# A hybrid decoder layer on eight cores: the bias table kept four times in HBM, the result written by two queues, the down projection in 256-column products

## The chip, the cores and the metric

The kernel runs on the 8 cores of one Trainium2 chip. Each core computes the output of 64 of the 512 positions. The metric is the device time in microseconds (us) of the slowest core; the cores exchange nothing. In the profile PE is TensorE (PEld its weight loads), DVE is VectorE, ACT ScalarE, POOL GpSimd and SP SyncE; SPq, ACTq and POOLq are the DMA queues that these issue to.

## The reference

One decoder layer over 512 positions of width 1024, in float32:

```
mod = silu(c) @ w_ada + b_ada                      # six vectors of 1024
h   = rmsnorm(x, g_mix) * (1 + sc_m) + sh_m
qa, ka, va, qb, kc, vc, ksl, vsl, kwn, vwn, gl = split(h @ w_in)
o_a = moba_attention(rmsnorm(qa), rmsnorm(ka), va)            # 8 heads
o_b = nsa_attention(rmsnorm(qb), compressed(kc, vc), selected(ksl, vsl), window(kwn, vwn), sigmoid(gl))
x   = x + gt_m * (concat(o_a, o_b) @ w_out)
h   = rmsnorm(x, g_ffn) * (1 + sc_f) + sh_f
gate, up = split(h @ w_gu)                         # 2816 each
out = x + gt_f * ((silu(gate) * up) @ w_down)
```

To every logit but those of the compressed keys a bias is added that depends on the head and on the distance between query and key: `tab[head, bucket(distance)]`. Beyond a distance of 128 the bucket is always the last one.

## The kernel before

**Stages.** Every core loads all of x, transposed and rotated so that its own 64 positions come last, and projects keys and values of all positions, in three phases of eight slabs of weights (slab `w`, one for each 128 of the 1024 input channels). Each slab is split into a rounded part (`whi`, made by ScalarE in `w_high`) and the remainder (`wlo`, VectorE in `w_low`), and TensorE multiplies in three passes. Between the slabs TensorE does smaller work: the early modulation in phase 1 (`rows`, `columns`), queries and gates and the key transposes (`turn_keys`) in phase 2, and in phase 3 the compression of keys and values (`hidden`). Twelve attention turns follow, then the output projection, the second norm, and the FFN: three steps of gate and up, then the down projection over 22 blocks of hidden channels (`N_HID`).

**Late modulation.** Four of the six modulation vectors are needed late. Their weights come in 32 pieces of 512 KB (`ada_l`, function `late`), and VectorE adds piece after piece into `acc_l` (L728 for the first of each eight, L731 for the rest), which raises the semaphore `s_lc`. From piece 8 on SyncE waits for `s_lc` before it issues a piece.

**Loads.** SyncE issues nearly all loads in one order written out by hand; a wait in that order holds up all behind it. In phase 3's stretch the order is: for each of four, piece 16 + j (waits for `s_lc` of 13 + j) and slab 20 + j (waits for a `wlo`); then for each of four, a slab of `w_out` and piece 20 + j (waits for `s_lc` of 17 + j). GpSimd issues the first nine FFN slabs, and the moves of `Kst` and `near`.

**The bias table.** `bvd` in HBM holds, for each of four groups of heads, 256 distances of four heads, 16 B a distance. TensorE and VectorE make it in SBUF (`bvs`, 4 partitions) at the start, and ScalarE's queue writes it. `near_in(q)` reads it back skewed: partition t of 64 gets 192 distances (3072 B) from distance t on, so neighbouring rows start 16 B apart and overlap. ScalarE's `bias_fill(q)` spreads `near` into `biasa` and `biasb`. `near_in(0)` follows the `Kst` moves; `near_in(1)` waits until `bias_fill(0)` is done. The second wait for the write is ScalarE's, ahead of the key copy that overwrites `bvs`.

**Query blocks.** `qbd` holds the queries as block diagonals. TensorE transposes them into a PSUM bank behind the last slab of phase 2 (`q_transposes`), and VectorE scales them into place in eight steps (L820), two for each of four variants. `hidden(0)`, which overwrites that bank, waits for `s_qbd`. Ahead of it in TensorE's order are the four product groups of slab 16, of which the third and fourth wait for banks that ScalarE's `phase2_out(0)` and `(1)` empty. Behind the eight steps VectorE's order has the sums of squares (`k_sums`), for which ScalarE waits in `phase2_out(2)`.

**The end.** The down projection accumulates in one bank, two halves of 64 partitions by 512 columns. After the last product VectorE multiplies by the gate and adds x, in two column halves c, and SyncE writes each half's two parts a.

Of the kernel before, what the change touches and what calls it, by code (L numbers as in the profile page):

```python
# [26 lines left out]
P = 128  # L27
# [44 lines left out]
def view(ap, dims, off=0):  # L72

    return bass.AP(ap.tensor, ap.offset + off, [list(ap.ap[0])] + dims)


def layer(nc, xT, xo, cols, shc, oneh, rel, off, gain, ada_e, ada_l, wkv1, wkv2, wq, w1, wo, gu0, gu1, dn,
          wgl, w2, out):

    bvd = nc.dram_tensor("bias_by_distance", (4, BVW, 4), F32, kind="Internal").ap()  # L80

    with ExitStack() as top:
        def sb(name, shape, dt=F32, ctx=top):
# [173 lines left out]
        T_BANK = [ps[5], ps[4]]  # L257
        NSA_BANK, MOBA_BANK = ps[0], ps[1]
        O_BANK = MOBA_BANK
        ph_w = lambda w: PH_W[w // KD]  # L260

        def f_slot(f):
            kind, i = order_f[f % NS]
            return rings[kind][:, i, :]
# [44 lines left out]
        def split_free(w):  # L309

            return w - 1 if w < KD else KD - 1 if w == KD else KD if w < KD + 3 else w - 2

        @block.sync
        def _(sp):
            for i in range(4):
                sp.dma_start(xs[:, 2 * i:2 * i + 2, :], xT[i]).then_inc(s_x[i], 16)
                if i == 0:
                    sp.dma_start(par[:, :], cols).then_inc(s_par, 16)

            def late(h):  # L320
                if h >= 8:

                    sp.wait_ge(s_lc, h - 7 if h < 12 else h - 3)
                sp.dma_start(late_slot(h), ada_l[h]).then_inc(late_sem(h)[0], 16)
                if h % KD == 5 and h < 3 * KD:
                    sp.wait_ge(s_lc, KD * (h // KD) + 1)
                    offset(h // KD + 1)

            def keyval(w):
                if KD <= w < KD + 2:  # L330

                    sp.wait_ge(s_bvp, 1)
                elif w >= 4:
                    sp.wait_ge(s_wlo, raw_free(w))
                sp.dma_start(raw_slot(w), wkv1[w] if w < KD else wkv2[w - KD]).then_inc(raw_sem(w)[0], 16)

            def mainw(j):
                if j >= 4:
                    sp.wait_ge(s_used, j - 3)
                src = ada_e[j] if j < I_Q else wq[j - I_Q] if j < I_C else w1[j - I_C] if j < I_O else wo[j - I_O]  # L340
                sp.dma_start(main[:, main_slot(j), :], src).then_inc(s_m[main_slot(j)], 16)

            def offset(v):
                sp.dma_start(offs[0:1, :], off[v:v + 1, :]).then_inc(s_off, 16)

            mainw(0)
            sp.dma_start(shp[:, :], shc).then_inc(s_shc, 16)
            keyval(0)
            mainw(1)
            keyval(1)  # L350
            sp.wait_ge(s_init, 1)
            offset(0)
            for kk in range(2, 4):
                mainw(kk)
                keyval(kk)
            late(0)
            for kk in range(4, KD):
                mainw(kk)
                late(kk - 3)
                keyval(kk)  # L360
            for h in range(5, 8):
                late(h)
            for j in range(4):
                mainw(I_Q + j)
                keyval(KD + 2 * j)
                keyval(KD + 2 * j + 1)
                late(8 + j)
            for j in range(4):
                mainw(I_C + j)
                late(12 + j)  # L370
                keyval(2 * KD + j)
            for j in range(4):
                late(16 + j)
                keyval(2 * KD + 4 + j)
            for j in range(4):
                mainw(I_O + j)
                late(20 + j)
            for h in range(24, 28):
                late(h)

            def ffn(f):
                kind, i = order_f[f % NS]
                if f >= NS:
                    sp.wait_ge(s_fu, f - NS + 1)
                elif kind == "n":
                    sp.wait_ge(s_pvB, 1)
                elif kind == "w":
                    sp.wait_ge(s_used, I_O + 1 + i)
                else:
                    sp.wait_ge(s_lc, 30 + 2 * i)  # L390
                if f < N_F - 1:
                    sp.dma_start(f_slot(f)[:, 0:f_width(f)], f_src(f)).then_inc(f_sem(f)[0], 16)
                else:
                    for i, s_ in enumerate((f_sem(f)[0], s_last)):
                        sp.dma_start(f_slot(f)[:, D * i:D * i + D], f_src(f)[:, D * i:D * i + D]).then_inc(s_, 16)

            for h in range(28, 32):
                late(h)
            for f in range(9, N_F):
                ffn(f)  # L400
            for c in range(2):
                sp.wait_ge(s_yo, c + 1)
                for a in range(2):
                    c_ = HALF * a + 256 * c
                    sp.dma_start(out[:, c_:c_ + 256], yo[64 * a:64 * a + 64, 1, 256 * c:256 * c + 256]
                                 ).then_inc(s_out, 16)
            sp.wait_ge(s_out, 64)

        @block.gpsimd
        def _(pool):  # L410
# [6 lines left out]
            def near_in(q):  # L417

                for a in range(2):
                    pool.dma_start(near[64 * a:64 * a + 64, :, :],  # L420
                                   bass.AP(bvd.tensor, (2 * a + q) * 4 * BVW, [[4, TOK], [1, 4 * NEAR]])
                                   ).then_inc(s_nin, 16)

            pool.wait_ge(s_ev1, 2)
            for g in range(2):
                for r in range(2):
                    pool.dma_start(Kst[64 * r:64 * r + 64, g, :, :], kcE[64 * g:64 * g + 64, r, :, :]
                                   ).then_inc(s_kstin, 16)
            pool.wait_ge(s_bvd, 16)
            near_in(0)  # L430
            pool.wait_ge(s_kstin, 64)
            for kv in range(2):
# [17 lines left out]
        def _(act):  # L450
# [26 lines left out]
            act.wait_ge(s_rsp, 1)  # L477
            nc.scalar.activation(rsb[:, :], ps[3][:, :], ACT.Copy).then_inc(s_rsb, 1)

            act.wait_ge(s_bvs, 1)  # L480
            act.dma_start(bvd, bvs).then_inc(s_bvd, 16)
            act.dma_start(wglS[:, :, :], wgl).then_inc(s_gl, 16)
            act.dma_start(w2S[:, :, :, :], w2).then_inc(s_w2, 16)
            for kk in range(KD):
# [38 lines left out]
            def kT_out(j):  # L523
                act.wait_ge(s_kT, j + 1)
                if j == 2:

                    act.wait_ge(s_bvd, 16)
                nc.scalar.activation(KT(j), MISC[:, :], ACT.Copy).then_inc(s_kTe, 1)

            def bias_fill(q):  # L530
# [38 lines left out]
            def phase2_out(t):  # L569
                if t < 3:  # L570
                    act.wait_ge(s_pp, 6 + t)
                else:
                    act.wait_ge(s_pw, 2 * KD)
                if t == 0:

                    act.wait_ge(s_kT, 4)
                keys_out(t, P2_BANK[t], 256, 4 + t).then_inc(s_ksq, 1)
                nc.scalar.activation(VB[:, t, :], P2_BANK[t][:, 256:512], ACT.Copy).then_inc(s_ev2, 1)

            for t in range(4):  # L580
                phase2_out(t)
# [74 lines left out]
            for s, w in enumerate(FSTEP):  # L656
                act.wait_ge(s_fu, KD * (s + 1))
                if s >= 2:
# [3 lines left out]
                n = w // P  # L662
                nc.scalar.activation(actT[:, 8 * s:8 * s + 2 * n, :].rearrange("p i t -> p (i t)"),
                                     ps[5 + s % 2][:, 0:n * P], ACT.Copy).then_inc(s_aTe, 1)

        @block.vector
        def _(dve):
# [147 lines left out]
            dve.wait_ge(s_gvd, 1)  # L815
            dve.wait_ge(s_init, 2)
            for v in range(4):
                for a in range(2):
                    r = slice(64 * a, 64 * a + 64)
                    i = nc.vector.tensor_scalar(qbd[r, v, :, 64 * a:64 * a + 64],  # L820
                                                view(MISC[r, 0 if v == 0 else 64:512], [[P, 4], [1, TOK]]),
                                                gv[r, v:v + 1], None, ALU.mult)
            i.then_inc(s_qbd, 1)


# [131 lines left out]
                   ).then_inc(s_act, 1)  # L957
            mod_late(V_GTF, MISC)
            dve.wait_ge(s_modl, 4)
            dve.wait_ge(s_y, 1)  # L960
            for c in range(2):
                c_ = slice(256 * c, 256 * c + 256)
                TT(yo[:, 0, c_], ps[0][:, c_], modl(V_GTF)[:, c_], ALU.mult).then_inc(s_yg, 1)  # L963
                dve.wait_ge(s_yg, c + 1)
                TT(yo[:, 1, c_], yo[:, 0, c_], x1[:, c_], ALU.add).then_inc(s_yo, 1)

        @block.tensor
        def _(pe):
# [182 lines left out]
            def hidden(j):  # L1151
                if j == 0:
                    pe.wait_ge(s_R, 4)
                    pe.wait_ge(s_qbd, 1)
                pe.wait_ge(s_m[main_slot(I_C + j)], main_count(I_C + j))
                for c4 in range(4):
                    c = 4 * j + c4
# [133 lines left out]
            for i in range(N_HID):  # L1291
# [4 lines left out]
                    pe.wait_ge(s_last, 16)  # L1296
                if i % 8 == 0:
                    pe.wait_ge(s_aTe, i // 8 + 1)
                for a in range(2):
                    c = D * (i % 2) + HALF * a  # L1300
                    mm = MM(ps[0][64 * a:64 * a + 64, :], actT[:, i, :], f_slot(f)[:, c:c + HALF],  # L1301
                            start=(i == 0), stop=(i == N_HID - 1))
                if i == 7:
                    act_transposes(2)
                if i == N_HID - 1:
                    mm.then_inc(s_y, 1)
                elif i % 2:
                    mm.then_inc(s_fu, 1)


# [106 lines left out]
```

## Time and profile before

| | |
|---|---|
| median of 2 runs | 273.94 us (273.59 to 274.29) |
| the profiled execution: time | 273.65 us |
| its span on the slowest core (core 6) | 271.7 us |
| spans of the eight cores | 268.2 to 271.7 us |
| TensorE, VectorE, ScalarE, GpSimd busy | 84%, 46%, 32%, 7% of the span |
| moved by the DMA engines | 84.66 MB, 312 GB/s |

The span runs from the first to the last instruction of a core; 2 us of the time lie around it. All rows are of core 6. The DMA share is the mean busy share of the core's 16 DMA engines. In a timeline a row is: start, duration, engine, line, instruction, what it writes and reads, its count, and in brackets the idle time before it and what ended it; several instructions may be merged into one row.

### The profile page before, as it was taken

To read this page: it belongs to the slowest core of one execution; us is meant where nothing else is said; L and a number is where in the kernel's file an instruction comes from. 1 tells how busy PE (TensorE), PEld (TensorE's weight loads), DVE (VectorE), ACT (ScalarE), POOL (GpSimd) and SP (SyncE) were. 2 spreads that over 40 slices of the span, in tenths; PEclk is the share of its full clock that TensorE was granted. 3 is DMA by queue.
4 is the path that set the end of the run, shared out by engine and by line. 5 is a ranking of instruction groups with operands and counts; after the bars stand their busy time and mean duration, and the time that the engine had idled before them with its cause. 6 is when DMAs were issued, how large, how long until landed. Compare 5 with 4: busy or idle time off the path is not lost.

```text
span 271.7 us, 3147 instructions; the slowest of 8 cores (268.2 to 271.7 us)
## 1 busy us (share of the span) xinstructions
PE 228.9 (84%) x1192; PEld 130.2 (48%) x1192; DVE 124.0 (46%) x227; ACT 86.6 (32%) x170; POOL 18.4 (7%) x30
## 2 busy tenths in 40 slices
PE   3288879999999999799999397796599999987662
PEld 1066657668765687566876254442223334422110
DVE  0737077767473849538848339842720101010002
ACT  5524122423831285358257215542300100000000
POOL 5000000000408000000022002000000000000000
PEclk9997979999999999999999959999779999999999
DMA  7999999999999999989999999999999999999971
GB/s 183 301 332 318 336 315 346 339 332 316 323 274 347 314 332 284 305 298 282 256 324 306 345 341 335 349 344 353 332 350 292 331 340 353 330 350 343 349 224 39
DMA packets 18390, 84.66 MB, mean 312 GB/s; under 512 B 2335, under 2 KB 3008, under 8 KB 12488
## 3 DMA queue, kind: packets, MB, share of 16 engines
q1 hardware_dynamic: 16024, 72.90, 81.9%
q0 software_dynamic: 1680, 10.77, 12.4%
q10 hardware_dynamic: 672, 0.81, 1.1%
q8 instruction: 9, 0.15, 0.2%
q14 instruction: 5, 0.04, 0.0%
HBM read 83.64 MB, written 0.28 MB: 309 GB/s over the span
## 4 chain that ended last, share of the span: by engine, by line
PE 45%; DMA 36%; DVE 8%; SPq 3%; issue 3%; ACT 3%; DVEq 0%
DMA ring_a<-ada_l_dram 16%; PE ps L1282 13%; DMA main<-dn_dram 12%; PE ps L1017 12%; DMA wraw<-wkv_dram 8%; PE ps L1038 3%; PE ps L1028 3%; PE ps L1212 3%; DVE acc_l L731 2%; PE ps L978 2%; PE ps L1116 1%; DVE acc_l L728 1%; PE ps L1301 1%; PE ps L1127 1%; PE ps L1089 1%
## 5 line engine op out<-in xcount | busy, mean ns | idle before, releaser
L1017 PE MATMUL ps<-whi,hhi 128*128 128x512 f32 x96 | 40.4, 421 | 0.0
L1017 PE MATMUL ps<-whi,hlo 128*128 128x512 f32 x96 | 38.1, 397 | 0.0
L1017 PE MATMUL ps<-wlo,hhi 128*128 128x512 f32 x96 | 38.0, 396 | 0.0
L731 DVE SCALAR_TENSOR_TENSOR acc_l<-ring_a,silc,acc_l 128x1024 f32<-128x1024 f32 x24 | 30.7, 1280 | 6.2 <-DMA ring_a<-ada_l_dram 5.6
L474 ACT ACTIVATE whi<-wraw 128x512 fp32r<-128x512 f32 (+1 forms) x20 | 14.3, 715 | 32.8 <-PE ps L1017 18.8
L713 DVE TENSOR_TENSOR wlo<-wraw,whi 128x512 fp32r<-128x512 f32 (+1 forms) x20 | 16.2, 810 | 16.5 <-ACT whi L474 11.2
L1017 PEld LDWEIGHTS ps<-whi,hhi 128*128 128x128 f32 x96 | 18.4, 192 | 10.3 <-issue 6.2
L1017 PEld LDWEIGHTS ps<-whi,hlo 128*128 128x128 f32 x96 | 18.3, 191 | 4.2
L1017 PEld LDWEIGHTS ps<-wlo,hhi 128*128 128x128 f32 x96 | 18.5, 192 | 3.3
L956 DVE TENSOR_TENSOR actn<-ps,sil 128x512 f32<-128x512 f32 (+1 forms) x3 | 1.9, 647 | 38.2 <-ACT sil L660 38.2
L1282 PE MATMUL ps<-ringz,xof 128*64 128x512 f32 (+1 forms) x64 | 15.2, 632 | 0.7 <-ACT xof L653 0.7
L1098 PE MATMUL ps<-shp,L 128*128 128x128 f32 x48 | 7.9, 293 | 9.0 <-DVE L L890 5.6
L612 ACT ACTIVATE PT<-ps 128x512 f32<-128x512 f32 x12 | 7.1, 597 | 22.3 <-PE ps L1098 22.3
L1098 PEld LDWEIGHTS ps<-shp,L 128*128 128x128 f32 x48 | 5.7, 148 | 16.5 <-DVE L L890 7.9
L963 DVE TENSOR_TENSOR h<-ps,mod 128x256 f32<-128x256 f32 x2 | 0.8, 420 | 27.0 <-PE ps L1301 27.0
L978 PE MATMUL ps<-main,silc 128*32 128x256 f32 x128 | 9.5, 418 | 3.0 <-DVE sh L695 2.1
L1301 PE MATMUL ps<-main,actT 128*64 128x512 f32 x32 | 7.7, 605 | 4.6 <-DMA main<-dn_dram 4.6
L660 ACT ACTIVATE sil<-ps 128x512 f32<-128x512 f32 (+1 forms) x3 | 1.7, 562 | 30.4 <-PE ps L1282 30.4
L487 ACT ACTIVATE hhi<-buf,sh 128x512 fp32r<-128x512 f32 x8 | 5.8, 725 | 15.8 <-DVE buf L703 15.8
L1282 PEld LDWEIGHTS ps<-ringz,xof 128*64 128x64 f32 x64 | 5.0, 158 | 9.8 <-issue 8.7
L1159 PE MATMUL ps<-main,R 128*64 128x256 f32 x64 | 7.8, 385 | 1.6 <-issue 1.6
L1089 PE MATMUL ps<-KTb,qbd 128*128 128x512 f32 x16 | 8.9, 643 | 0.0
(183 smaller groups left out, 354.6 us busy)
## 6 DMA issues: line engine op xcount, KB each, us to landing
ring_a<-ada_l_dram SPq DMA_DIRECT2D x28, 512.0 KB, 18.1
main<-ada_e_dram SPq DMA_DIRECT2D x8, 1024.0 KB, 18.6
main<-wq_dram SPq DMA_DIRECT2D x4, 1024.0 KB, 23.1
main<-w_dram SPq DMA_DIRECT2D x4, 1024.0 KB, 20.0
main<-wo_dram SPq DMA_DIRECT2D x4, 1024.0 KB, 9.9
ringz<-gu_dram POOLq DMA_DIRECT2D x4, 1024.0 KB, 18.2
main<-gu_dram SPq DMA_DIRECT2D x4, 1024.0 KB, 20.2
main<-dn_dram SPq DMA_DIRECT2D x4, 1024.0 KB, 32.7
```

The lines of the kernel that those rows point to most:

```text
L474: nc.scalar.activation(split(0, w), raw_slot(w), ACT.Copy).then_inc(s_whi, 1)
L713: TT(split(1, w), raw_slot(w), split(0, w).bitcast(F32), ALU.subtract).then_inc(s_wlo, 1)
L731: ins = STT(acc_l[:, :], w_, s_, acc_l[:, :], ALU.mult, ALU.add)
L978: mm = MM(MISC[q:q + 32, 256:512], view(silc[:, k:k + 1], [[0, 32]]), main[:, main_slot(e), 256 * k:256 * k + 256], start=(k < 4), stop=(k ...
L1017: mm = MM(bank[:, :], H[h][:, kk, P * t:P * t + P], split(p, w)[:, c0:c0 + 512], start=(kk == 0 and i == 0), stop=(kk == KD - 1 and i == 2))
L1028: mm = MM(Q_BANK[64 * a:64 * a + 64, :], ho[:, kk, :], main[:, main_slot(I_Q + j), c:c + HALF], start=(kk == 0), stop=(kk == KD - 1))
L1038: mm = MM(ps[b][:, :], split(w, kk)[:, P * b:P * b + P], H[h][:, kk, :], start=(kk == 0 and i == 0), stop=(kk == KD - 1 and i == 2))
L1089: MM(S_BANK[t % 2][:, :], qbd[:, v, p, :], KT(k), start=True, stop=True).then_inc(s_S, 1)
L1098: mm = nc.tensor.transpose(T_BANK[t % 2][:, P * j:P * j + P], L[:, t % 4, P * j:P * j + P], ident)
L1212: mm = MM(O_BANK[64 * a:64 * a + 64, :], mixT[:, kk, :], main[:, main_slot(j), c:c + HALF], start=(kk == 0), stop=(kk == KD - 1))
L1282: mm = MM(ps[1 + 2 * (s % 2) + b][64 * a:64 * a + 64, 0:w], h2T[:, kk, :], f_slot(f)[:, c:c + w], start=(kk == 0), stop=(kk == KD - 1))
L1301: mm = MM(ps[0][64 * a:64 * a + 64, :], actT[:, i, :], f_slot(f)[:, c:c + HALF], start=(i == 0), stop=(i == N_HID - 1))
```

## The change

- The table in HBM gets four copies; copy c starts c distances (16 B each) later. Row t is read from copy t mod 4, so that every row begins at a multiple of 64 B. GpSimd writes the four copies in four transfers, as soon as `bvs` is there; ScalarE wrote the one before. The readers wait for four transfers.
- Partitions 64 to 127 of `qbd` are filled by ScalarE in four steps ahead of `phase2_out(0)`, partitions 0 to 63 by VectorE in four. `hidden(0)` waits for both.
- The down projection is done in products of 256 columns, with a bank of its own for each column half c. VectorE starts on half 0 when its bank is done.
- Part a = 0 of the result is written by SyncE's queue, part a = 1 by ScalarE's.

```diff
-    bvd = nc.dram_tensor("bias_by_distance", (4, BVW, 4), F32, kind="Internal").ap()
+    bvd = nc.dram_tensor("bias_by_distance", (4, 4, BVW, 4), F32, kind="Internal").ap()
...
+        Y_BANK = [ps[0], ps[3]]
...
+        def result(queue, a):
+            for c in range(2):
+                queue.wait_ge(s_yo, c + 1)
+                c_ = HALF * a + 256 * c
+                queue.dma_start(out[:, c_:c_ + 256], yo[64 * a:64 * a + 64, 1, 256 * c:256 * c + 256]
+                                ).then_inc(s_out, 16)
...
-            for c in range(2):
-                sp.wait_ge(s_yo, c + 1)
-                for a in range(2):
-                    ...
+            result(sp, 0)
             sp.wait_ge(s_out, 64)
...
                     pool.dma_start(near[64 * a:64 * a + 64, :, :],
-                                   bass.AP(bvd.tensor, (2 * a + q) * 4 * BVW, [[4, TOK], [1, 4 * NEAR]])
+                                   bass.AP(bvd.tensor, (2 * a + q) * 16 * BVW,
+                                           [[16, TOK // 4], [4 * BVW, 4], [1, 4 * NEAR]])
                                    ).then_inc(s_nin, 16)
+
+            pool.wait_ge(s_bvs, 1)
+            for c in range(4):
+                pool.dma_start(bvd[:, c, 0:BVW - c, :], bvs[:, c:BVW, :]).then_inc(s_bvd, 16)
...
-            pool.wait_ge(s_bvd, 16)
+            pool.wait_ge(s_bvd, 64)
...
-            act.wait_ge(s_bvs, 1)
-            act.dma_start(bvd, bvs).then_inc(s_bvd, 16)
...
-                    act.wait_ge(s_bvd, 16)
+                    act.wait_ge(s_bvd, 64)
...
+            act.wait_ge(s_qtp, 1)
+            act.wait_ge(s_gvd, 1)
+            act.wait_ge(s_init, 2)
+            for v in range(4):
+                i = nc.scalar.activation(qbd[64:P, v, :, 64:P],
+                                         view(MISC[64:P, 0 if v == 0 else 64:512], [[P, 4], [1, TOK]]),
+                                         ACT.Copy, scale=gv[64:P, v:v + 1])
+            i.then_inc(s_qbd, 1)
+
             for t in range(4):
                 phase2_out(t)
...
+            result(act, 1)
...
             for v in range(4):
-                for a in range(2):
-                    ...
+                i = nc.vector.tensor_scalar(qbd[0:64, v, :, 0:64],
+                                            view(MISC[0:64, 0 if v == 0 else 64:512], [[P, 4], [1, TOK]]),
+                                            gv[0:64, v:v + 1], None, ALU.mult)
             i.then_inc(s_qbd, 1)
...
-            dve.wait_ge(s_y, 1)
             for c in range(2):
                 c_ = slice(256 * c, 256 * c + 256)
-                TT(yo[:, 0, c_], ps[0][:, c_], modl(V_GTF)[:, c_], ALU.mult).then_inc(s_yg, 1)
+                dve.wait_ge(s_y, c + 1)
+                TT(yo[:, 0, c_], Y_BANK[c][:, 0:256], modl(V_GTF)[:, c_], ALU.mult).then_inc(s_yg, 1)
...
-                    pe.wait_ge(s_qbd, 1)
+                    pe.wait_ge(s_qbd, 2)
...
-                for a in range(2):
-                    c = D * (i % 2) + HALF * a
-                    mm = MM(ps[0][64 * a:64 * a + 64, :], actT[:, i, :], f_slot(f)[:, c:c + HALF],
-                            start=(i == 0), stop=(i == N_HID - 1))
+                for b in range(2):
+                    for a in range(2):
+                        c = D * (i % 2) + HALF * a + 256 * b
+                        mm = MM(Y_BANK[b][64 * a:64 * a + 64, 0:256], actT[:, i, :], f_slot(f)[:, c:c + 256],
+                                start=(i == 0), stop=(i == N_HID - 1))
+                    if i == N_HID - 1:
+                        mm.then_inc(s_y, 1)
```

## Rows read from the trace of the kernel before

**Rows 1.** The page: its first line and the totals of the DMA engines.

```profile
span 271.7 us, 3147 instructions; the slowest of 8 cores (268.2 to 271.7 us)
...
DMA packets 18390, 84.66 MB, mean 312 GB/s; under 512 B 2335, under 2 KB 3008, under 8 KB 12488
```

**Rows 2.** Windows of core 6: busy us by engine, clock, DMA share, GB/s.

```profile
104.00:106.00 2.00, 2.00 (x13) 1.67 (x12) 1.90 (x3) 1.79 (x6) 0.00 (x0) 1.00 1.18 357
106.00:110.00 4.00, 2.66 (x12) 1.84 (x10) 3.90 (x9) 0.76 (x3) 0.00 (x0) 1.00 0.94 182
110.00:116.00 6.00, 5.73 (x36) 4.07 (x38) 3.21 (x7) 2.12 (x6) 0.00 (x0) 1.00 0.99 336
128.00:130.00 2.00, 2.00 (x11) 1.63 (x10) 1.90 (x3) 0.54 (x2) 0.00 (x0) 1.00 0.59 182
130.00:142.00 12.00, 12.00 (x66) 9.50 (x65) 7.73 (x14) 5.23 (x9) 0.98 (x2) 1.00 0.99 300
180.00:262.00 82.00, 69.87 (x335) 24.17 (x331) 10.72 (x17) 9.38 (x18) 0.00 (x0) 0.96 1.00 335
```

**Rows 3.** Chain of waits; then timelines of SyncE, VectorE, TensorE.

```profile
97.57 20.90 DMA wraw<-wkv_dram
...
128.30 0.33 SPq L324 DMA_DIRECT2D ring_a<-ada_l_dram  x1
...
126.39 0.69 DVE L744 SCALAR_TENSOR_TENSOR rsb<-ps,gff 128x512 f32<-128x512 f32 x1
...
121.73 1.03 PE L1127 MATMUL ps<-acc_l,ones 128*64 128x512 f32 x4
```

**Rows 4.** DMA queues by packets, MB, share: 104:110, then 72:84 us.

```profile
q0 software_dynamic: 83, 0.39, 52.9%
q1 hardware_dynamic: 207, 1.03, 48.3%
...
q0 software_dynamic: 287, 0.93, 29.3%
```

**Rows 5.** DMA queues, 40 to 60 us.

```profile
q1 hardware_dynamic: 1576, 6.71, 98.3%
```

**Rows 6.** DMA totals, 84 to 90 us.

```profile
DMA packets 660, 2.37 MB, mean 395 GB/s; under 512 B 75, under 2 KB 75, under 8 KB 522
```

**Rows 7.** Timeline of GpSimd, then the chain of waits near its start.

```profile
69.76 2.22 POOL L427 DMA_DIRECT2D Kst<-kcE  x4 [65.73 <-ACT kcE L503]
...
9.96 23.79 DMA ring_a<-ada_l_dram
```

**Rows 8.** Timelines of VectorE, ScalarE and TensorE around the query blocks.

```profile
106.21 3.96 DVE L820 TENSOR_SCALAR qbd<-ps,gv 64x256 f32<-64x256 f32 x8
...
105.28 0.39 ACT L578 ACTIVATE VB<-ps 128x256 f32<-128x256 f32 x1
105.54 0.40 ACT L494 ACTIVATE buf<-ps 128x256 f32<-128x256 f32 x1
...
110.66 0.39 ACT L497 ACTIVATE VA<-ps 128x256 f32<-128x256 f32 x1 [3.90 <-DVE kstat L751]
...
110.27 1.95 PE L1159 MATMUL ps<-main,R 128*64 128x256 f32 x16 [1.61 <-issue]
```

**Rows 9.** Timelines of TensorE and of the end; a DMA issue group.

```profile
115.14 1.95 PE L1159 MATMUL ps<-main,R 128*64 128x256 f32 x16
...
264.45 1.89 PE L1301 MATMUL ps<-ring_a,actT 128*64 128x512 f32 x8
...
266.46 0.42 DVE L963 TENSOR_TENSOR h<-ps,mod 128x256 f32<-128x256 f32 x1 [27.01 <-PE ps L1301]
...
267.37 2.46 SPq L405 DMA_DIRECT2D out_dram<-h  x4
267.71 0.42 DVE L965 TENSOR_TENSOR h<-h,x 128x256 f32<-128x256 f32 x1
...
out_dram<-h SPq DMA_DIRECT2D x4, 64.0 KB, 2.1
```

More of the change, by code:

```diff
@@ L400, in _ @@
                 ffn(f)
-            for c in range(2):
-                sp.wait_ge(s_yo, c + 1)
-                for a in range(2):
-                    c_ = HALF * a + 256 * c
-                    sp.dma_start(out[:, c_:c_ + 256], yo[64 * a:64 * a + 64, 1, 256 * c:256 * c + 256]
-                                 ).then_inc(s_out, 16)
+            result(sp, 0)
             sp.wait_ge(s_out, 64)
@@ L817, in _ @@
             for v in range(4):
-                for a in range(2):
[L819 to L822, printed above, removed]
+                i = nc.vector.tensor_scalar(qbd[0:64, v, :, 0:64],
+                                            view(MISC[0:64, 0 if v == 0 else 64:512], [[P, 4], [1, TOK]]),
+                                            gv[0:64, v:v + 1], None, ALU.mult)
             i.then_inc(s_qbd, 1)
@@ L1298, in _ @@
                     pe.wait_ge(s_aTe, i // 8 + 1)
-                for a in range(2):
-                    c = D * (i % 2) + HALF * a
-                    mm = MM(ps[0][64 * a:64 * a + 64, :], actT[:, i, :], f_slot(f)[:, c:c + HALF],
-                            start=(i == 0), stop=(i == N_HID - 1))
+                for b in range(2):
[5 more added lines that the diff above has]
+                        mm.then_inc(s_y, 1)
                 if i == 7:
                     act_transposes(2)
-                if i == N_HID - 1:
-                    mm.then_inc(s_y, 1)
-                elif i % 2:
+                if i % 2 and i < N_HID - 1:
                     mm.then_inc(s_fu, 1)
```

## The prediction

> **What bounds the kernel now.** I read the span and the DMA totals of the page first: the core moves 84.66 MB in 271.7 us, a mean of 312 GB/s [rows 1]. The windows then show how full the sixteen DMA engines are: their share is 0.99 in 130 to 142 us and 1.00 in 180 to 262 us, but 0.59 in 128 to 130 us, and in 106 to 110 us the engines are at 0.94 and move only 182 GB/s, about half of the 336 and 357 GB/s on either side [rows 2]. So there are three places where time can be had: work that makes DMA engines slow, the hole at 128 us, and what follows the last load. A TensorE that waits elsewhere is worth nothing by itself.
>
> The chain of waits gives the order. A weight slab of the second projection is issued at 97.57 us and lands at 118.49 us; ScalarE then splits it and builds `biasb`, VectorE works through its list to the first step of the third late modulation (L728, right behind L744), and SyncE, which waits for exactly that step, issues the next load at 128.30 us [rows 3]. The queue had run dry just then. Behind this point the DMA engines never idle again until the end [rows 2], so the last load lands as much earlier as this issue does, provided the work behind it is the same. What follows the last slab is the tail.
>
> **The table in HBM: what the row reads cost.** `near_in` issues two transfers of 64 rows of 3072 B, once at 72 us and once at 101.5 us. The second pair shows best: queue q0 carries nothing else in 104 to 110 us. Its packets take 52.9% of 16 engines for 6 us, or 3.17 us of all engines, for 0.39 MB [rows 4]. In 40 to 60 us, where queue q1 loads slabs of 3072 B a row, among others, 6.71 MB take 98.3% of 20 us, so 0.393 MB would take 1.15 us [rows 5]. The excess is 2.0 us. The windows agree: 2 x 357 + 4 x 182 GB/s is 1.44 MB in 104 to 110 us, which at the 336 GB/s behind it would be 4.3 us, an excess of 1.7 us [rows 2]. Queue q1 keeps its rate beside it (1.03 MB in 48.3% of the same 6 us, 355 GB/s), so it is these reads that are slow, not the time.
>
> The first pair runs beside four transfers of `Kst` (0.54 MB, SBUF to SBUF). q0 takes 29.3% of 12 us, 3.52 us of all engines, for 0.93 MB [rows 4]; at the rate of rows 5 that is 2.73 us, excess 0.8 us. Its bounds are 0, if the stage's low rate is something else (the six microseconds after 84 us run at 395 GB/s and give part of it back [rows 6]), and 2.0 us, as for the second pair. I take 0.8.
>
> How much of this excess does a start at a multiple of 64 B remove? Nothing in the trace shows row reads of this table from other starts. The bounds are none and all. Three properties of the rows could be to blame: their length, their start at odd multiples of 16 B, and that 64 of them overlap within 4 KB. Length is excluded, since the slabs of rows 5 have rows of the same 3072 B. The change alters both others: starts go to multiples of 64 B, and the rows of one transfer lie in four copies, 16 KB in all. I take the full removal, 2.8 us, with 0 and 4.0 us as bounds; that the new layout is slower still is rival (D).
>
> The Trainium skill speaks against this. In "DMA: Bandwidth & Descriptors", section "How a descriptor splits into AXI transactions", a descriptor that does not start at a multiple of 256 B only fetches the unused bytes below its start as well. By that rule a row of 3072 B from a multiple of 16 B costs on average 120 B more, an estimate of 4%, and one from a multiple of 64 B still 96 B, so the reads would gain under 1% and the sum would be the tail alone. It does not account for the factor of 2.8 in rows 4 and 5.
>
> **Where the saving goes.** Both pairs lie ahead of the slab that lands at 118.49 us: the first in the backlog behind which it waits for 20.9 us [rows 3], the second within those. So it lands 2.8 us earlier, near 115.7 us. Everything else that could hold the chain is earlier: the packets of `near` are through by 110 us, ScalarE is free at 112.2 us, and the sum of the second late modulation, which TensorE reduces at 121.7 to 122.8 us, would be asked for at 126.4 - 2.8 = 123.6 us [rows 3]. That last one has 0.8 us to spare, so it would bind only beyond 3.6 us. SyncE's issue moves from 128.30 to 125.5 us. Next late are the issues from 132 us on, which follow TensorE's third phase: they hardly move, but there are some 5 us of transfers queued at 141 us (5.8 MB issued in 128.3 to 137 us, at 335 GB/s), so the engines should stay fed.
>
> **The write of the table.** Four transfers of 4 rows of up to 4 KB from GpSimd take the place of one from ScalarE. GpSimd sits idle from its fills until 69.8 us [rows 7], so its four issues cost it nothing, and `near_in` waits for them only at 72 us; ScalarE's third key copy, the other waiter, comes at 101 us. What is not hidden is 48 KB more in a saturated queue, 48 KB / 325 GB/s = 0.15 us. If only four engines carry it, 12 KB each at 21 GB/s is 0.6 us on those, and the load of `ring_a` that starts TensorE's long stage lands at 33.77 us [rows 7]. Bounds 0 to +0.6, taken +0.15. The cover is GpSimd's idleness; were it gone, four issues of 0.59 us as in rows 9 would delay `Kst` by 2.4 us.
>
> **`qbd` split between VectorE and ScalarE.** VectorE's eight steps take 3.96 us at 483 ns each; four remain, so it is 1.98 us earlier at the squares [rows 8]. ScalarE had stood 3.90 us for those squares, and TensorE 1.61 us before `hidden(0)` for `qbd` [rows 8]. ScalarE gets a new wait, for the query transposes (end 105.9 us), ahead of `phase2_out(0)`; behind it are queued all four `phase2_out`, and TensorE waits for the first two with its third and fourth product groups of phase 3. Four steps of 256 columns come at ScalarE's spacing of 0.26 us from PSUM [rows 8], 1.1 us in all; bounds 1.1 to 2.0, the latter VectorE's time. So `qbd` is there at 108.2 us instead of 110.2. `phase2_out(0)` ends at 107.9 and `(1)` at 108.7 us instead of 105.7 and 106.5, and TensorE, which reaches them at 107.0 us, loses about 0.9 us there and gets to `hidden(0)` at 109.4 instead of 110.27 us. Net 0.9 us earlier in the third phase, 0 to +1 us worse if ScalarE's steps are slow. ScalarE is then free at 110.3 instead of 112.2 us, before the next slab (landed 113.0 us, now about 110.5). None of this is on the DMA chain; it only makes room for the slab that arrives earlier. Taken at 0.
>
> **Down projection in 256 columns.** Twice as many products of half the length. The compression products have this very form, 64 columns of weights and 256 columns moving: sixteen take 1.95 us; eight of 512 take 1.89 us [rows 9]. So a slab costs the same, and TensorE waits for its slabs anyway. What changes is the end: the first half's bank is complete about 0.43 us before the second (a quarter of a slab's 1.72 us of streaming), so VectorE starts at 266.03 instead of 266.46 us [rows 9]. Its four steps remain a chain of 0.46, 0.34, 0.45 and 0.42 us, the second bank being ready at 266.34 us, 0.5 us before it is asked for: done at 267.70 instead of 268.13 us.
>
> **Result by two queues.** Now SyncE issues four transfers at 0.59 + 0.04 us, from 267.37 us, the last at about 269.24 us, which lands 2.1 us later [rows 9]. With two queues each issues two: the last pair starts at 267.73 us, right after VectorE. That is 1.5 us earlier (the 0.43 us included). ScalarE has nothing left to do there. Bounds: if the two queues' transfers finish one behind the other, some 0.6 us is lost, so 0.9; at best 1.6. Taken 1.5.
>
> **Sum.** -2.8 (reads) + 0.15 (write) + 0 (`qbd`) - 1.5 (tail) = -4.15 us. The profiled execution took 273.65 us for a span of 271.7 us, and the median of the runs is 273.94 us, 0.3 us above it; I apply the sum to the median: 269.8 us, 1.5% less. 2% of 273.94 is 5.5 us and is about what a measurement of this kernel can tell from no change.
>
> **The rivals.** (A) The starts are not what slows the row reads, because an odd start only adds the few bytes below it, or because the cost lies in the repeated reading of a few KB, of which the four copies take nothing. Then q0 takes 3.2 us for the second pair as before, and only the tail is gained: 273.94 - 1.5 + 0.15 = 272.6 us. For it speaks that the first pair shows so little excess with the same starts; against it the size of the second's. Chance 0.22. This is also what the rule of "DMA: Bandwidth & Descriptors" in the Trainium skill, above, would give. (B) The reads get quick, but the issue at 128.3 us or the loads behind it do not follow, since VectorE's list or the third phase of TensorE (0.9 us earlier at most) sets them; the hole grows instead. Half of the 2.8 us would be lost: 271.2 us. For it speaks that TensorE is busy without a gap from 110 to 142 us [rows 2], against it the 0.8 us of room and the queued 5 us worked out above. Chance 0.15. (C) The first pair is as dear as the second, and the full 4.0 us come back: 273.94 - 4.0 + 0.15 - 1.5 = 268.6 us, a little less if the third phase's 0.9 us counts too, 267.7 us. Chance 0.13. (D) Slower: the row reads get dearer. The four copies lie 4096 B apart, and rows t to t+3 sit at nearly the same offset in all four, so that an engine's four rows may meet at one place of the memory where they now lie side by side. Its place is q0 at 72 and 101.5 us; it outweighs the tail from 0.7 us more a pair on, and with half as much again (4.8 us for the second pair, 1.6 us more for each) the end is 272.6 + 3.2 = 275.8 us. For it speaks only that reads so close together are slow today; against it that nothing of the kind shows in the big slabs. Chance 0.05. The forecast has 0.45.
>
> **How the numbers follow.** The forecast's own range is 268.8 to 270.8 us. With (A), (B) and most of (C) the range is 268.2 to 272.8 us; left out are (D) and part of (C), together about 1 in 10. Faster by over 2%, that is below 268.46 us: half of (C) and a little of the forecast, 0.12. Slower by over 2% needs reads twice as dear: 0.02. Within 2%: 0.86.
>
> **What would show it.** After the change q0 in the six microseconds of the second `near` pair should take about 1.2 us of all engines instead of 3.2, and no window there should fall below 300 GB/s. The slab ahead of `biasb` should land near 115.7 us and SyncE's issue stand near 125.5 us. VectorE should have four `qbd` steps of 0.48 us, ScalarE four of 0.26 us spacing, and TensorE should stand under 1 us in the fourth product group of phase 3. The last slab should land near 262.5 us, VectorE end 2.5 us behind it, and the span 2.5 us after the last pair of issues, near 267.5 us. The forecast is wrong if the row reads keep 3.2 us, or if they fall and the slab of `wraw` still lands near 118 us, or if the hole at 128 us widens by what the reads gave.

## The result, and the profile after

The changed kernel takes 271.7 us (median of 11 runs, 270.88 to 272.23), the kernel before on the same chip 275.05 us (median of 10). Two of those ten runs (282.61 and 288.94 us) fell in a slower state of the chip; without them the median is 274.6 us, and ratios and mean spans here leave such runs out. The ratio is 0.989, with a 95% interval of 0.987 to 0.992. On another chip, in experiment 6, it was 0.993 (0.990 to 0.995). So the change is worth about 1%, 2 to 3 us, where 4.15 us were forecast. 271.7 us lies within the wide range of 268.2 to 272.8 us, but outside the forecast's own 268.8 to 270.8 us.

The time is that of the slowest of eight cores, and which core that is changes from run to run. The mean of the eight spans is steadier: over the runs of one kernel on one chip it varies by 0.2 to 0.4 us (standard deviation). It is used below wherever parts of a microsecond matter, and is always held against the kernel before on the same chip, since chips differ by over 1 us.

The windows of the changed kernel, core 6 (columns as in rows 2), then its DMA queues in 104 to 110 us and in 72 to 84 us:

```profile
104.00:106.00 2.00, 2.00 (x12) 1.73 (x11) 1.93 (x3) 1.24 (x3) 0.36 (x1) 1.00 0.99 326
106.00:110.00 4.00, 3.16 (x16) 2.27 (x14) 3.62 (x7) 2.42 (x8) 0.00 (x0) 1.00 1.02 315
110.00:116.00 6.00, 5.64 (x31) 3.71 (x32) 3.36 (x6) 3.43 (x12) 0.00 (x0) 1.00 1.00 339
...
128.00:130.00 2.00, 2.00 (x17) 1.24 (x14) 1.60 (x2) 0.55 (x2) 0.00 (x0) 1.00 0.38 160
130.00:142.00 12.00, 12.00 (x66) 9.78 (x65) 8.15 (x14) 3.87 (x7) 0.00 (x0) 1.00 0.90 288
...
180.00:262.00 82.00, 66.05 (x375) 26.97 (x375) 10.72 (x17) 6.42 (x13) 0.00 (x0) 0.96 1.00 339
```

```profile
q1 hardware_dynamic: 377, 1.59, 80.9%
q0 software_dynamic: 69, 0.33, 19.8%
...
q0 software_dynamic: 278, 0.90, 29.3%
```

The stretch of 182 GB/s [rows 2] is gone: it is 315 GB/s now. In the same six microseconds q1 moves 1.59 MB instead of 1.03, beside q0's rows [rows 4]. But in 72 to 84 us q0 takes 29.3% of the engines, as before. On this core the DMA engines are less busy than before behind 128 us (0.38 and 0.90 against 0.59 and 0.99). That is this core: in the mean of the eight cores they are idle for 1.98 us between 116 and 142 us, before for 2.14 us.

The chain around the slab that lands ahead of `biasb`: the start of the chain in the chain of waits, then the timelines of ScalarE and SyncE:

```profile
9.31 26.29 DMA ring_a<-ada_l_dram
...
118.66 0.63 ACT L485 ACTIVATE whi<-wraw 128x512 fp32r<-128x512 f32 x1 [5.21 <-DMA wraw<-wkv_dram]
...
128.34 0.33 SPq L335 DMA_DIRECT2D ring_a<-ada_l_dram  x1
```

Read alone, this says that nothing moved: 118.66 and 128.34 us, where rows 3 had 118.49 and 128.30. But this core started late: the load that opens TensorE's long stage landed at 35.6 us instead of 33.77 [rows 7]. That varies from core to core (33.1 to 35.6 us) and, in the mean, did not move. So the same views were read on all eight cores of each profile. Mean of eight cores of one profiled execution, us; "q0" is q0's share of 100 to 114 us times 14 us, "MB" what a core moves in 100 to 116 us, "slab lands" is the start of the `whi` step that waits for it, "tail" runs from TensorE's last product to the end of the span:

| kernel | first `ring_a` | q0 | MB | slab lands | SyncE issues | last product | tail | span |
|---|---|---|---|---|---|---|---|---|
| before | 34.12 | 3.06 | 4.78 | 118.13 | 127.94 | 265.27 | 5.35 | 270.62 |
| before, exp. 5 | 33.56 | 3.13 | 4.78 | 118.05 | 127.86 | 264.24 | 5.38 | 269.62 |
| changed | 34.04 | 1.53 | 5.33 | 116.83 | 126.51 | 264.50 | 4.04 | 268.54 |
| changed, exp. 6 | 33.94 | 1.45 | 5.31 | 116.46 | 126.16 | 263.86 | 4.04 | 267.90 |

(Experiments 5 and 6 ran on one chip.) Now the change shows: 0.53 to 0.55 MB more by 116 us, which at 335 GB/s is 1.6 us, and the slab and SyncE's issue 1.3 to 1.7 us earlier. The last product, though, is only 0.77 and 0.38 us earlier in these profiles; the account of the prediction comes back to that.

The query blocks: VectorE, ScalarE and TensorE of core 6 (rows of before: [rows 8]):

```profile
108.08 1.65 DVE L838 TENSOR_SCALAR qbd<-ps,gv 64x256 f32<-64x256 f32 x4
...
107.80 1.55 ACT L593 ACTIVATE qbd<-ps,gv 64x256 f32<-64x256 f32 x4 [1.56 <-PE ps L1081]
109.37 0.38 ACT L503 ACTIVATE buf<-ps 128x256 f32<-128x256 f32 x1
...
110.36 0.50 PE L1035 MATMUL ps<-whi,hhi 128*128 128x512 f32 x1 [1.21 <-ACT VB L587]
...
112.08 1.95 PE L1177 MATMUL ps<-main,R 128*64 128x256 f32 x16
```

TensorE no longer stands 1.61 us at `hidden(0)`, and stands 1.21 us at the third product group for ScalarE's `VB` instead. The end (rows of before: [rows 9]), and the two issue groups of the result with their time to landing:

```profile
263.99 1.90 PE L1320 MATMUL ps<-ring_a,actT 128*64 128x256 f32 x16
...
265.57 0.42 DVE L981 TENSOR_TENSOR h<-ps,mod 128x256 f32<-128x256 f32 x1 [30.41 <-PE ps L1320]
...
266.48 1.26 SPq L321 DMA_DIRECT2D out_dram<-h  x2
266.48 1.45 ACTq L321 DMA_DIRECT2D out_dram<-h  x2
266.82 0.42 DVE L983 TENSOR_TENSOR h<-h,x 128x256 f32<-128x256 f32 x1
...
out_dram<-h SPq DMA_DIRECT2D x2, 64.0 KB, 2.0
out_dram<-h ACTq DMA_DIRECT2D x2, 64.0 KB, 2.3
```

Sixteen products of 256 columns take 1.90 us where eight of 512 took 1.89. VectorE starts 0.32 us ahead of the end of the last product instead of 0.12 us behind it. SyncE's stretch of four issues, 2.46 us, is down to two on each queue.

### The profile page after: what moved, and what is told of

Read it like the earlier page. It is cut to its first block, busy times and chain, and to the rows that moved or that the text cites. A ratio compares the mean times of both kernels' runs of the same rounds, so it can differ in the third digit from the quotient of the medians.

```text
span 269.9 us, 3327 instructions; the slowest of 8 cores (266.9 to 269.9 us)
## 1 busy us (share of the span) xinstructions
PE 227.1 (84%) x1280; PEld 134.1 (50%) x1280; DVE 122.6 (45%) x223; ACT 88.1 (33%) x174; POOL 20.4 (8%) x34
## 4 chain that ended last, share of the span: by engine, by line
PE 59%; DMA 28%; DVE 6%; SPq 3%; ACT 2%; issue 2%; DVEq 0%; ACTq 0%
PE ps L1035 21%; DMA ring_a<-ada_l_dram 16%; PE ps L1300 14%; DMA main<-dn_dram 12%; PE ps L1056 3%; PE ps L1046 3%; PE ps L1177 3%; PE ps L1230 3%; PE ps L996 2%; PE ps L1134 1%; DVE acc_l L750 1%; PE ps L1145 1%; PE ps L1320 1%; PE ps L1107 1%; PE ps L1116 1%
## 5 line engine op out<-in xcount | busy, mean ns | idle before, releaser
L732 DVE TENSOR_TENSOR wlo<-wraw,whi 128x512 fp32r<-128x512 f32 (+1 forms) x20 | 17.0, 851 | 17.0 <-ACT whi L485 17.0
L996 PE MATMUL ps<-main,silc 128*32 128x256 f32 x128 | 10.3, 447 | 3.5 <-DVE sh L714 3.5
L1320 PE MATMUL ps<-main,actT 128*64 128x256 f32 x64 | 7.8, 385 | 4.2 <-DMA main<-dn_dram 4.2
L1320 PE MATMUL ps<-ringm,actT 128*64 128x256 f32 x48 | 5.8, 385 | 3.8 <-DMA ringm<-dn_dram 3.8
L681 ACT ACTIVATE actT<-ps 128x512 f32<-128x512 f32 (+1 forms) x3 | 1.7, 561 | 21.7 <-PE ps L1286 21.7
```

The source lines that it names most:

```text
L732: TT(split(1, w), raw_slot(w), split(0, w).bitcast(F32), ALU.subtract).then_inc(s_wlo, 1)
L996: mm = MM(MISC[q:q + 32, 256:512], view(silc[:, k:k + 1], [[0, 32]]), main[:, main_slot(e), 256 * k:256 * k + 256], start=(k < 4), stop=(k ...
L1320: mm = MM(Y_BANK[b][64 * a:64 * a + 64, 0:256], actT[:, i, :], f_slot(f)[:, c:c + 256], start=(i == 0), stop=(i == N_HID - 1))
```

## The experiments

**1 to 3: each part alone**, on one chip. Experiment 1 is the table, its copies, their writing by GpSimd and the reads, put into the kernel before:

```diff
-                                   bass.AP(bvd.tensor, (2 * a + q) * 4 * BVW, [[4, TOK], [1, 4 * NEAR]])
+                                   bass.AP(bvd.tensor, (2 * a + q) * 16 * BVW,
+                                           [[16, TOK // 4], [4 * BVW, 4], [1, 4 * NEAR]])
...
+            pool.wait_ge(s_bvs, 1)
+            for c in range(4):
+                pool.dma_start(bvd[:, c, 0:BVW - c, :], bvs[:, c:BVW, :]).then_inc(s_bvd, 16)
...
-            act.wait_ge(s_bvs, 1)
-            act.dma_start(bvd, bvs).then_inc(s_bvd, 16)
```

> The kernel before with the table part alone (four copies, written by GpSimd, rows read from multiples of 64 B). Theory 1 (the row reads get quick, and what they free moves the last load as far as the DMA work shrinks): queue q0 takes 1.5 us of all engines for the second pair instead of 3.1 us, and the last slab lands 1.6 us earlier in the mean of the eight cores, time -1.6 us (ratio 0.994). Theory 2 (the freed time is partly lost again in the hole at 128 us and behind it, because TensorE's third phase does not move): the same q0, SyncE's issue that stands at 127.9 us in the mean 1.4 us earlier, but the last slab only 0.8 us, time -0.8 us (0.997). Rival 3 (the table costs more at the start than it gives): time not below the kernel before.

Experiment 2 has the products of 256 columns with `Y_BANK`, and `result` on two queues; experiment 3 the four ScalarE steps, the four VectorE steps and the wait for 2.

> The kernel before with the tail alone (down projection in 256-column products with two banks, result by two queues). Theory 1: the last slab lands where it did, from TensorE's last product to the end of the span 1.3 us less (5.35 us before, 4.04 us after, means of eight cores), time -1.3 us, ratio 0.995. Rival: the products of 256 columns cost TensorE more between the slabs, and the gain is under 0.8 us.

> The kernel before with the query blocks split between VectorE and ScalarE, and nothing else. Theory 1 (ScalarE's new wait takes back what the shorter VectorE list gives): hidden(0) starts within 0.3 us of the kernel before, counted from the second near pair, TensorE stands about 1.2 us ahead of the fourth product group instead of 1.6 us ahead of hidden(0), time unchanged within 0.5 us. Rival (as predicted): hidden(0) 0.9 us earlier. Rival 2: the later phase2_out costs DMA issues, time +0.5 us or more.

**4: ScalarE's steps moved**, in the changed kernel, on the same chip:

```diff
-            act.wait_ge(s_qtp, 1)
-            ...
-            i.then_inc(s_qbd, 1)
             for t in range(4):
+                if t == 2:
+                    act.wait_ge(s_qtp, 1)
+                    ...
+                    i.then_inc(s_qbd, 1)
                 phase2_out(t)
```

> The changed kernel with ScalarE's four query-block steps moved behind phase2_out(1). Theory 2 (TensorE's third phase is what limits the loads behind 128 us): TensorE's third phase starts without a stand of 1.2 us, hidden(0) comes 1.5 us earlier and so does the first load of GpSimd for the FFN (140.8 us in the mean), and the last slab lands 0.5 to 1.5 us earlier than in the changed kernel: ratio 0.984 to 0.987 to the kernel before instead of 0.989. Rival (only the DMA work counts, and the end follows no engine): hidden(0) moves as said, but the last slab stays, ratio 0.989.

Measured against the kernel before on that chip (median 272.29 us, mean span of 27 runs 268.85 us):

| exp. | kernel | ratio (interval) | mean span, us |
|---|---|---|---|
| 1 | table alone | 0.997 (0.995 to 0.999) | 267.58 (-1.27) |
| 2 | tail alone | 0.997 (0.994 to 1.000) | 267.77 (-1.08) |
| 3 | query blocks alone | 1.000 (0.998 to 1.003) | 268.72 (-0.13) |
| 4 | all three, blocks behind `phase2_out(1)` | 0.989 (0.987 to 0.992) | 266.26 (-2.59) |

The means of the parts add up: -1.27 - 1.08 - 0.13 = -2.48, against -2.59 for all of them with the blocks moved; the changed kernel itself did not run on this chip. In experiment 1 q0 is 1.46 us as expected. Its time moved by 0.8 us, as theory 2 said, but the reason given there does not show. On this chip, from SyncE's issue near 126 us to the last slab but one, experiments 1, 2, 3 and 4 take 131.95, 131.98, 131.92 and 132.03 us in the mean of the cores. Between these four profiles whatever was gained ahead of that issue is there at the end as well. So theory 1 of experiment 1 had the path right and the size a little high (1.6 us forecast, 1.27 in the mean span); the slowest core blurs the rest. In experiment 2 the tail is 4.01 us: theory 1.

In experiment 3 `hidden(0)` starts 8.77 us behind the second near pair (8.92 in the kernel before): theory 1, ScalarE takes back nearly all that VectorE gives. In experiment 4 it starts 7.34 us behind, and GpSimd's first FFN load stands at 138.54 us in the mean instead of 140.8.

**5 to 8: on one chip**, the kernel before once more, the changed kernel, the changed kernel without the split of the query blocks (VectorE's eight steps kept, `hidden(0)` waiting for 1), and the kernel of experiment 4.

> The kernel before once more, profiled on the chip of the runs beside it, since the place of the last slab differs by over 1 us between chips. Both theories: q0 takes about 3.1 us for the second pair, hidden(0) stands near 109.9 us; the last slab's place here is what the others of this set are held against.

> The changed kernel once more, beside the two variants of this set. Theory 2 (the query-block split gives and takes the same, and the freed DMA time is partly lost): ratio 0.988 to 0.992 to the kernel before. Rival (the parts help each other: table and tail alone gave 0.997 each): 0.988 or less.

> The changed kernel without the split of the query blocks (VectorE makes all eight steps). Theory 2: the split is worth nothing, ratio equal to the changed kernel's within 0.002. Rival (the split makes room for the slab that lands earlier): the changed kernel is faster than this one by 0.003 or more, and here ScalarE's whi ahead of biasb or TensorE's hidden(0) stands later.

> ScalarE's query-block steps behind phase2_out(1), once more, on the same chip as the changed kernel. Its third phase of TensorE ends 2.2 us earlier (first load of GpSimd at 138.5 instead of 140.8 us in the means so far). Theory 2 (that phase limits what the quick reads give): 0.002 to 0.005 below the changed kernel's ratio. Rival (only the DMA work counts): equal within 0.001.

| exp. | kernel | ratio (interval) | mean span, us |
|---|---|---|---|
| - | before (14 runs) | 1 | 269.97 |
| 6 | changed | 0.993 (0.990 to 0.995) | 267.37 (-2.60) |
| 7 | changed, no split | 0.991 (0.988 to 0.994) | 267.28 (-2.69) |
| 8 | changed, blocks behind | 0.993 (0.991 to 0.995) | 267.34 (-2.63) |

The three are the same within their noise. The changed kernel's 0.993 lies just above the 0.988 to 0.992 of its theory 2; that the parts help each other, its rival, is refuted. TensorE on core 4, in experiment 6, experiment 7 and experiment 8 in turn; the first row is the third product group, the others are `hidden(0)`:

```profile
107.71 0.50 PE L1035 MATMUL ps<-whi,hhi 128*128 128x512 f32 x1 [1.21 <-ACT VB L587]
...
109.44 1.95 PE L1177 MATMUL ps<-main,R 128*64 128x256 f32 x16
```

```profile
112.04 1.95 PE L1166 MATMUL ps<-main,R 128*64 128x256 f32 x16 [1.61 <-issue]
```

```profile
108.26 1.95 PE L1177 MATMUL ps<-main,R 128*64 128x256 f32 x16 [0.39 <-issue]
```

With the steps behind `phase2_out(1)` the stand of 1.21 us is gone and 0.39 us is left, the third phase is 1.4 us shorter ahead of `hidden(0)`, and the mean span does not move (267.34 against 267.37 us): the rival of experiments 4 and 8 holds, TensorE's third phase is off the path.

**9 to 11: which property of the reads it is.** Experiment 9, in the changed kernel: the copies are not shifted, so the rows start at multiples of 16 B as before but lie in four copies, where neighbours don't overlap (rows four apart still do):

```diff
-                pool.dma_start(bvd[:, c, 0:BVW - c, :], bvs[:, c:BVW, :]).then_inc(s_bvd, 16)
+                pool.dma_start(bvd[:, c, :, :], bvs[:, :, :]).then_inc(s_bvd, 16)
...
-                                           [[16, TOK // 4], [4 * BVW, 4], [1, 4 * NEAR]])
+                                           [[16, TOK // 4], [4 * BVW + 4, 4], [1, 4 * NEAR]])
```

> The changed kernel with four unshifted copies: row t is still read from copy t mod 4, so neighbouring rows do not overlap, but every row begins at an odd or even multiple of 16 B again. Theory A (the start is what slows the reads): q0 takes about 3.1 us of all engines for the second pair as in the kernel before, and the mean span is that of the tail alone, 1.3 us above the changed kernel. Theory B (the overlap within 4 KB is what slows them): q0 takes 1.5 us and the span is that of the changed kernel.

Experiments 10 and 11, one execution each, replace the first two dimensions by `[0, TOK]` and by `[8, TOK]`:

> The changed kernel with all 64 rows of a transfer read from the same 3072 B at an aligned start (so the bias it adds is that of one row, a change of the computation). Theory A (start): q0 takes 1.5 us for the second pair, although the overlap is total. Theory B (overlap): 3 us or more.

> The changed kernel with row t read from 32 t bytes on in one run of memory (another bias than the reference's, a change of the computation). Theory A1 (a multiple of 32 B is enough): q0 takes 1.5 us for the second pair. Theory A2 (it takes 64 B): half of the rows are slow, q0 takes 2.2 to 3.1 us.

DMA queues in 104 to 110 us of core 1, for the kernel before (experiment 5), then experiments 9, 10 and 11:

```profile
q0 software_dynamic: 88, 0.39, 54.2%
q1 hardware_dynamic: 228, 0.95, 47.4%
```

```profile
q1 hardware_dynamic: 344, 1.50, 78.1%
q0 software_dynamic: 88, 0.38, 23.0%
```

```profile
q1 hardware_dynamic: 286, 1.20, 67.5%
q0 software_dynamic: 89, 0.38, 27.9%
```

```profile
q1 hardware_dynamic: 323, 1.36, 76.1%
q0 software_dynamic: 92, 0.39, 25.1%
```

In all of them q0 carries 0.38 to 0.39 MB in 88 to 92 packets, so it is not the number or the size of the packets that differs. The table has the means of eight cores (experiments 5 and 6 on one chip, 9 to 11 on another):

| exp. | rows start at multiples of | bytes that 64 rows cover | q0, us | MB in 100 to 116 us | slab lands |
|---|---|---|---|---|---|
| 5 (before) | 16 B | 4 KB | 3.13 | 4.78 | 118.05 |
| 6 (changed) | 64 B | 16 KB | 1.45 | 5.31 | 116.46 |
| 9 | 16 B | 16 KB | 1.48 | 5.30 | 116.48 |
| 10 | one aligned start | 3 KB | 2.14 | 4.65 | 118.83 |
| 11 | 32 B | 5 KB | 1.55 | 5.00 | 117.56 |

Experiment 9 refutes theory A: with starts at multiples of 16 B the reads are as quick as in the changed kernel, ratio 0.991 (0.988 to 0.994), mean span 3.11 us below the kernel before on its chip. Experiment 10 shows the other half: all rows start at one multiple of 64 B and overlap totally, and the core moves least of all. Its mean span is 0.7 us below the kernel before on its chip, less than the tail alone gives (1.1 us). So it is not the start that slows the reads. What is left of the prediction's properties is the rereading of one small piece of the table (theory B): the copies help because they spread the reads, not because they align them. By what mechanism the memory does this no run shows.

Theory B's own figure was missed, though: experiment 10's q0 takes 2.14 us, neither the 1.5 us of A nor the 3 us or more of B, and in experiment 11 it takes 1.55 us, the figure of A1, while 0.3 MB fewer move than in the changed kernel and the slab lands 1.1 us later. q0's share does not hold the whole loss. In the rows above, the rate of q1 while its packets are busy is 334 GB/s in the kernel before, where q0 itself was slow, and 320 in experiment 9; in experiments 10 and 11 it is 296 and 298 GB/s, so there part of the loss falls on the loads beside the reads. The bytes of a window show both, one queue's share does not.

One rival is not closed. The changed kernel and experiment 9 also name the 64 rows as 16 by 4, the kernel before and experiments 10 and 11 as one dimension of 64, and no run reads a single copy as 16 by 4. Among the three with the one dimension the bytes rise from 4.65 to 4.78 and 5.00 MB as the rows cover 3, 4 and 5 KB, and the aligned rows of experiment 10 moved fewest, which speaks for the spread; whether the rest, up to 5.30 MB, is all spread or in part the order of the rows, is open.

**12: the first pair.** The changed kernel with `near_in(0)` reading copy 0 alone, from multiples of 16 B:

```diff
+                    rows_ = [[16, TOK // 4], [4 * BVW, 4]] if q else [[4, TOK]]
...
-                                           [[16, TOK // 4], [4 * BVW, 4], [1, 4 * NEAR]])
+                                   bass.AP(bvd.tensor, (2 * a + q) * 16 * BVW, rows_ + [[1, 4 * NEAR]])
```

> The changed kernel with the first pair of row reads back at multiples of 16 B (copy 0 alone), the second pair as changed. Theory 1 (the first pair had no excess to lose): mean span within 0.3 us of the changed kernel, q0 in 68 to 92 us unchanged at 3.4 us, last slab in place. Rival (the first pair gives part of the gain though q0 does not show it): mean span 0.5 to 0.8 us above the changed kernel, the slab ahead of biasb later by as much.

Ratio 0.993 (0.990 to 0.996); mean span 2.21 us below the kernel before on its chip, where experiment 9 was 3.11 below on that chip and the changed kernel 2.60 below on another; slab at 117.14 us. So the first pair is worth 0.4 to 0.9 us, although q0 in 68 to 92 us is 3.5 us with the narrow reads and 3.4 without. The bytes of 68 to 100 us say 0.3 to 0.4 us: 10.26 MB here, 10.36 in the changed kernel and 10.41 in experiment 9. This leans to the rival; with four runs, and no run of the changed kernel beside it, the size stays open.

No version beats the changed kernel clearly: experiments 4, 7, 8 and 9 have ratios of 0.989 to 0.993, within its two intervals (0.987 to 0.995 in all).

## Why the prediction came out as it did

- **The sum.** Forecast -4.15 us; measured -2.6 us in the mean span, and -2 to -3 us in the time. The sign, the order of the parts and the path were right. That 271.7 us lies in the range is owed to the width that the rivals gave it: it stands between the 271.2 us of (B) and the 272.6 us of (A), and neither happened as described. The term that was mis-sized is the reads: -2.8 us taken, -1.27 us measured alone (experiment 1), some 1.5 us in all (-2.6 less the tail's 1.1).
- **Size of the excess.** The second pair was put at an excess of 2.0 us, to fall from 3.17 to 1.15 us of all engines; it fell from 3.06 to 1.5 us, and the bytes of 100 to 116 us, which hold this pair alone, say 1.6 us. The first pair's 0.8 us was read from q0's share, which did not change at all; the bytes of 68 to 100 us rose from 10.31 to 10.36 MB, 0.2 us, and experiment 12 puts the worth at 0.3 to 0.9 us. "Full removal" was too much for the two together.
- **The cause of the slow reads.** The prediction named two properties, the start and the overlap within 4 KB, and left open which it is. Rival (A) held that if it were the overlap, the four copies would take nothing. Its first half is true, its second false: four copies over 16 KB are enough.
- **Where a row starts.** Experiment 9 shows no gain from starts at multiples of 64 B over 16 B: 1.48 against 1.45 us. In the Trainium skill, "DMA: Bandwidth & Descriptors", section "How a descriptor splits into AXI transactions", an odd start only adds the bytes below it; by that rule the alignment gains under 1%, an estimate, and the trace agrees. The prediction set the rule aside because the factor of 2.8 is far above it; the rule was right about starts, and the factor has another cause.
- **Where the saving goes.** Right in the mean: through the slab (1.3 to 1.6 us earlier) and SyncE's issue (1.4 to 1.7 us) to the end. On core 6 alone the prediction's own sign of being wrong was there, a slab near 118 us, and only the eight cores together show otherwise.
- **The stretch behind that issue.** On the chip of experiments 1 to 4 the stretch from that issue to the last slab but one is constant. On the chip of experiments 5 to 8 it was 0.7 to 1.1 us longer in the three kernels with quick reads (132.9 to 133.3 us against 132.2). Rival (B), a hole that grows because of TensorE's third phase, does not explain it: experiment 8 moved that phase by 1.4 us for nothing, and between 116 and 142 us the DMA engines idle no longer than before (1.95 us in experiment 6, 2.83 in experiment 5). Nor is the DMA lead lost on the way: by 255 us a core has moved 82.69 MB in experiment 6 and 82.03 in experiment 5, 82.45 and 81.93 in the first two profiles, still 0.5 to 0.7 MB more. What is missing goes missing in the last 10 us, where the engines finish one after another: from 259 to 260 us they are 70% busy in experiment 6 and 96% in experiment 5, yet the last products end 0.38 us apart. Part of it is chance, as these are single executions: the profile of experiment 5 has a mean span 0.35 us below that of its kernel's runs, the one of experiment 6 is 0.53 us above. How much is left beyond that stays open.
- **The write of the table.** +0.15 us taken; the first `ring_a` landing moved from 34.12 to 34.04 us in the mean, no cost seen. Rival (D), dearer reads through the copies, did not occur.
- **The query blocks.** Taken at 0, and 0 it is. The step inside it missed: ScalarE's four steps take 1.55 us, not 1.1, so TensorE stood 1.21 us instead of 0.9, and `hidden(0)` came 0.2 us earlier instead of 0.9.
- **The tail.** -1.5 us taken; 5.35 to 4.04 us is -1.3, within its bounds of 0.9 to 1.6. VectorE starts 0.44 us earlier against the last product (0.43 forecast). The 0.2 us missing are in what follows the last issue: from there to the end of the span it is now 2.1 us instead of 1.9, with two queues landing at once.
- **The metric.** The sum was made on one core and applied to the slowest. In experiment 6 the slowest core lies 2.6 us above the mean of the eight, in the kernel before 1.7; so a gain of 2.6 us in the mean became 1.6 us in the time. That is not a lasting trait of the changed kernel: in its runs on the first chip the distance is 1.8 us.

## What to carry to other kernels

A DMA whose rows reread the same few KB of HBM can cost twice the engine time and hold up the core's other transfers; spread the rows over copies before caring where they start, and measure it by the bytes that a window moves, not by one queue's share. In a kernel whose DMA engines are full, count a change by the DMA time it frees ahead of the issue that ends the next hole; moving the compute beside it by 1.4 us was worth nothing. For changes under 1% read the same event on all eight cores and compare means on one chip, since one core's profile can hide a gain of 1.5 us behind a late start of 1.9 us.

## What the hardware showed unexpectedly

- Two transfers of 64 rows of 3072 B, each within 4 KB of HBM: 0.39 MB take 3.1 us of all sixteen engines; the same rows in four copies, 16 KB in all, 1.5 us, from multiples of 16 B and of 64 B alike.
- Four ScalarE steps of 64 partitions by 256 columns with a scale from SBUF come 0.39 us apart, while copies of 128 partitions by 256 columns from PSUM come 0.27 us apart.
